# Compressed-branch cache held in operand order: no page transposes, keys and values loaded apart

### What does this kernel compute?

```python
def compress(rows, pos, w1, w2):
    Bn, L = rows.shape[:2]
    n_cmp = (L - CMP_BLOCK) // CMP_STRIDE + 1
    idx = jnp.arange(n_cmp)[:, None] * CMP_STRIDE + jnp.arange(CMP_BLOCK)[None, :]
    blocks = rows[:, idx] + pos[:, None, :]
    flat = jnp.swapaxes(blocks, 2, 3).reshape(Bn, n_cmp, N_KV_HEADS, CMP_BLOCK * HEAD_DIM)
    return jax.nn.gelu(flat @ w1) @ w2

def compress_kv(cmp_rows, lp):
    kc = rms_norm(compress(cmp_rows[..., 0, :], lp['cmp_pos'][0], lp['cmp_w1'][0], lp['cmp_w2'][0]),
                  lp['qk_norm'][1])
    vc = compress(cmp_rows[..., 1, :], lp['cmp_pos'][1], lp['cmp_w1'][1], lp['cmp_w2'][1])
    return kc, vc
...
    past_cmp = cmp_pool[page_table, layer].reshape(Bn, P, N_KV_HEADS, 2, HEAD_DIM)
    kc, vc = compress_kv(jnp.concatenate([past_cmp.astype(cmp_new.dtype), cmp_new], axis=1), lp)
```

### What does the change do?

The cache is handed to the kernel in another order, made before the launch: for a page, keys and values apart, the 128 partitions are (token parity, feature) and the 256 columns (head, token / 2 mod 8, token / 16). The products read the loaded pages directly, in runs of 8 elements; the transposes and copies stay only for the prompt. A load now brings the keys or the values of one page (128 KB, 128 rows of 1 KB), and the page number is read for each. Each half of a space has its own semaphores, and is loaded again once its own products are done. `half_in` makes TensorE wait for a half's 16 loads. The key sums of the sequence before move behind the products of the value half.

```diff
@@ -440,15 +440,15 @@
             stream_act(act, z, copy_out)
 
 
-def load_compress_pages(eng, m, io, b, odd):
+def load_compress_pages(eng, m, io, b, odd, halves=None):
 
     u = b % 2
-    for j in range(odd, NPG, 2):
-        r = eng.value_load(m.ptab[0:1, b * NPG + j:b * NPG + j + 1], min_val=0, max_val=N_PHYS - 1)
-        page = io["cache_kv_cmp"][bass.ds(r, 1)].rearrange("n l (p q) h k d -> q p (n l h k) d", q=2)
-        for r2 in range(2):
-            eng.dma_start(view(m.cmp_pages[u][(j % 2) * 64:(j % 2) * 64 + 64, j // 2, r2 * HD:], (P, 8), (1, HD)),
-                          page[r2]).then_inc(m.cmp_pages_in[odd][u], 16)
+    for kv in range(2):
+        if halves is not None:
+            eng.wait_ge(halves, 2 * (b - 2) + kv + 1)
+        for j in range(odd, NPG, 2):
+            r = eng.value_load(m.ptab[0:1, b * NPG + j:b * NPG + j + 1], min_val=0, max_val=N_PHYS - 1)
+            eng.dma_start(m.cmp_pages[u][:, kv, j, :], io["cmp_turned"][bass.ds(r, 1), kv].rearrange("n p c -> p (n c)")).then_inc(m.cmp_pages_in[odd][2 * u + kv], 16)
 
 
 def compress_weights(sp, m, io):
...
@@ -490,13 +483,16 @@
             self.kc, self.vc = m.kc_p[:], m.vc_p[:]
 
 
+FROM_PROMPT = 4 * len(HEADS_IN)
+
+
 def phase_compress(nc, m, io):
 
     kv_flat = NKV * 2 * HD
     with ExitStack() as ctx:
         sb = lambda n, sh: ctx.enter_context(nc.sbuf_tensor(n, sh, F32))
         psm = lambda n, sh: ctx.enter_context(nc.psum_tensor(n, sh, F32))
-        xT, late, pre, gel = sb("cmp_xT", [P, 4 * 8 * P]), sb("cmp_late_half", [P, 512]), sb("cmp_pre", [P, 512]), sb("cmp_gelu", [P, 512])
+        xT, late, pre, gel = sb("cmp_xT", [P, 2, 512]), sb("cmp_late_half", [P, 512]), sb("cmp_pre", [P, 512]), sb("cmp_gelu", [P, 512])
         ksq, kinv = sb("cmp_ksq", [P, 2 * NC_S]), sb("cmp_kinv", [P, 2 * NC_S])
         posb = sb("cmp_posb", [P, 1])
         hw = sb("head_work", [P, NH, HD])
@@ -522,20 +518,17 @@
             m.store(sp, dram(io["s_kv_cmp"], 0, (kv_flat, NTS), (1, kv_flat)), m.proj[:NTS, 2, O_KV:O_KV + kv_flat])
             load_compress_pages(sp, m, io, 1, 0)
             for b in range(2, NB):
-                sp.wait_ge(turned, seqs[b - 2].end)
-                load_compress_pages(sp, m, io, b, 0)
+                load_compress_pages(sp, m, io, b, 0, halves)
             sp.wait_ge(m.p_cmp_out, 32)
-            sp.wait_ge(turned, seqs[NB - 2].end)
+            sp.wait_ge(halves, 2 * NB - 2)
             for r2 in range(2):
-                sp.dma_start(view(m.cmp_pages[0][:, 0, r2 * HD:], (P, 8), (1, HD)),
+                sp.dma_start(view(m.cmp_pages[0][:, 0, 0, r2 * HD:], (P, 8), (1, HD)),
                              dram(io["p_kv_cmp"], r2 * 512, (1024, P), (HD, 8), (1, HD))).then_inc(m.p_pages_in, 16)
 
         @block.gpsimd
         def _(pool):
             for b in range(1, NB):
-                if b > 1:
-                    pool.wait_ge(turned, seqs[b - 2].end)
-                load_compress_pages(pool, m, io, b, 1)
+                load_compress_pages(pool, m, io, b, 1, halves if b > 1 else None)
 
         @block.tensor
         def _(pe):
@@ -544,34 +537,39 @@
                     pe.wait_ge((stored_v, stored_a)[n % 2], (n - 4) // 2 + 1)
                 return tps[:, n % 4, :]
 
-            def turn(q, kv):
-                for g in range(q.tiles):
-                    out = bank(q.first[kv] + g)
-                    for c in range(4):
-                        h, j = divmod(4 * g + c, q.tiles)
-                        pair = q.pages[:, j, (h * 2 + kv) * P:(h * 2 + kv + 1) * P]
-                        mm = pe.transpose(out[:, c * P:(c + 1) * P], pair, m.const("by_pair"))
-                    mm.then_inc(turned, 1)
+            def turn_prompt(kv):
+
+                out = bank(FROM_PROMPT + kv)
+                for h in range(NKV):
+                    mm = pe.transpose(out[:, h * P:(h + 1) * P], m.cmp_pages[0][:, 0, h, kv * P:(kv + 1) * P], m.const("by_pair"))
+                mm.then_inc(turned, 1)
 
             def turn_heads(q, t):
                 r = ROWS[t]
                 pe.wait_ge(pairs_ready, t + 1)
                 for g in range(4):
-                    out = bank(q.heads + g)
+                    out = bank(4 * t + g)
                     for c in range(3):
                         mm = pe.transpose(out[:, c * P:c * P + r], view(hw[:r, 2 * (3 * g + c), :], (1, P)), m.const("ident")[:r, :r])
                     mm.then_inc(turned, 1)
 
+            def half_in(s, kv):
+                if s < NB:
+                    for odd in range(2):
+                        pe.wait_ge(m.cmp_pages_in[odd][s % 2 * 2 + kv], (s // 2 + 1) * (8 * NPG))
+
             def half_blocks(s, q, kv):
-                done = q.first[kv] + q.tiles
-                pe.wait_ge(stored_v, (done + 1) // 2)
-                pe.wait_ge(stored_a, done // 2)
+                if s == PROMPT:
+                    pe.wait_ge((stored_v, stored_a)[kv], FROM_PROMPT // 2 + 1)
                 if s:
                     pe.wait_ge(summed, 2 * s - 1 + kv)
                 for rp in range(8):
-                    mov = view(xT[:, rp * 16:], (q.tiles * P, NKV), (P, q.tiles), (1, 16))
-                    mm = pe.matmul(view(zps[:, kv, :], (q.hb, NKV), (16, q.tiles), (1, 16)), m.w1[:, kv, rp, :], mov,
-                                   start=(rp == 0), stop=(rp == 7))
+                    if s == PROMPT:
+                        mov, out = view(xT[:, kv, rp * 16:], (P, NKV), (1, 16)), view(zps[:, kv, :], (16, NKV), (1, 16))
+                    else:
+                        mov = view(q.pages[:, kv, 0, rp * 8:], (64, NKV), (256, NPG), (1, 8))
+                        out = view(zps[:, kv, :], (q.hb, NKV), (8, NPG), (1, 8))
+                    mm = pe.matmul(out, m.w1[:, kv, rp, :], mov, start=(rp == 0), stop=(rp == 7))
                 mm.then_inc(halves, 1)
 
             def second_layer(s, q):
@@ -603,32 +601,29 @@
             for s, q in enumerate(seqs):
                 if s == PROMPT:
                     pe.wait_ge(m.p_pages_in, 32)
-                else:
-                    for odd in range(2):
-                        pe.wait_ge(m.cmp_pages_in[odd][s % 2], (s // 2 + 1) * (16 * NPG))
-                turn(q, 0)
+                    turn_prompt(0)
+                    turn_prompt(1)
+                half_in(s, 0)
                 half_blocks(s, q, 0)
                 if s:
                     second_layer(s - 1, seqs[s - 1])
                 if s in HEADS_IN:
                     turn_heads(q, HEADS_IN.index(s))
-                turn(q, 1)
+                half_in(s, 1)
+                half_blocks(s, q, 1)
                 if s:
                     key_sums(s - 1, seqs[s - 1])
-                half_blocks(s, q, 1)
             second_layer(NB, seqs[NB])
             key_sums(NB, seqs[NB])
 
-        def store_turned(eng, copy, q, kv, me, sem):
-            for g in range(q.tiles):
-                n = q.first[kv] + g
-                if n % 2 == me:
-                    eng.wait_ge(turned, n + 1)
-                    copy(xT[:, g * 512:(g + 1) * 512], tps[:, n % 4, :]).then_inc(sem, 1)
+        def store_prompt(eng, copy, me, sem):
+            n = FROM_PROMPT + me
+            eng.wait_ge(turned, n + 1)
+            copy(xT[:, me, :], tps[:, n % 4, :]).then_inc(sem, 1)
 
         def store_heads(eng, copy, q, t, me, sem):
             for g in range(4):
-                n = q.heads + g
+                n = 4 * t + g
                 if n % 2 == me:
                     eng.wait_ge(turned, n + 1)
                     copy(m.qkT[:, 3 * g:3 * g + 3, t * P:t * P + ROWS[t]], view(tps[:, n % 4, :], (P, 3), (1, ROWS[t]))).then_inc(sem, 1)
...
@@ -745,7 +740,8 @@
 
             act.wait_ge(pos_ready, 1)
             for s, q in enumerate(seqs):
-                store_turned(act, act.copy, q, 0, 1, stored_a)
+                if s == PROMPT:
+                    store_prompt(act, act.copy, 1, stored_a)
                 if s:
                     gelus(s - 1, seqs[s - 1])
                 move_half(s, q, 0)
@@ -753,13 +749,12 @@
                     values(s - 1, seqs[s - 1])
                 if s in HEADS_IN:
                     store_heads(act, act.copy, q, HEADS_IN.index(s), 1, stored_a)
-                store_turned(act, act.copy, q, 1, 1, stored_a)
+                move_half(s, q, 1)
                 if s:
                     root(s - 1, seqs[s - 1])
                 if s == 2:
                     for t in range(3):
                         head_root(t)
-                move_half(s, q, 1)
                 if s == 6:
                     for t in range(3):
                         r = ROWS[2 - t]
...
@@ -2696,9 +2691,9 @@
             pages = ctx.enter_context(ExitStack())
             sbr = lambda n, sh: pages.enter_context(nc.sbuf_tensor(n, sh, F32, side="right"))
             m.w1, m.w2 = sbr("cmp_w1s", [P, 2, 8, P]), sbr("cmp_w2s", [P, HD])
-            m.cmp_pages = [sbr("cmp_pages0", [P, 8, 2 * NKV * 2 * HD])]
```

(19 more changed lines are left out.)

### What does the profiler show before the change?

The page is one execution under the profiler, slowest core; times in us unless marked ns, Lnnn a source line. Parts: engine busy times, 40 slices in busy tenths (PEclk is TensorE's granted clock), DMA queues, the critical chain, the costliest instruction groups (busy, mean ns, idle before and its releaser), DMA issues. The chain is left out here.

```text
span 1819.6 us, 27837 instructions
## 1 busy us (share of the span) xinstructions
PE 1524.4 (84%) x9180; PEld 1203.5 (66%) x9180; DVE 1115.0 (61%) x1633; ACT 824.2 (45%) x1064; POOL 273.1 (15%) x359
## 2 busy tenths in 40 slices
PE   3799999998976987877705389969999999999997
PEld 2799998555655774555502267757877788788785
DVE  4243432455422575655698744277888788788788
ACT  4132321343442543444300433246677577678676
POOL 0100002434200005664260000000001001001000
PEclk9899999999975668998757689979999999999998
DMA  5944447999812629998300264249999999999996
GB/s 161 227 129 144 146 122 153 171 158 165 125 34 48 210 92 186 211 212 190 69 0 4 101 201 163 96 145 356 341 352 344 346 371 354 351 367 336 359 365 244
DMA packets 326053, 370.73 MB, mean 204 GB/s; under 512 B 194614, under 2 KB 228691, under 8 KB 315619
## 3 DMA queue, kind: packets, MB, share of 16 engines
q1 hardware_dynamic: 309138, 324.04, 59.0%
q0 software_dynamic: 15696, 45.64, 10.9%
q10 hardware_dynamic: 1152, 0.26, 0.1%
HBM read 361.79 MB, written 25.24 MB: 213 GB/s over the span
## 5 line engine op out<-in xcount | busy, mean ns | idle before, releaser
L154 DVE TENSOR_TENSOR w_low<-w_raw,w_high 128x2048 fp32r<-128x2048 f32 x212 | 484.0, 2290 | 134.3 <-ACT w_high L150 133.9
L150 ACT CAST w_high<-w_raw 128x2048 fp32r<-128x2048 f32 x212 | 404.4, 1911 | 197.2 <-PE ex_Y L161 63.0
L159 PE MATMUL ex_A<-w_high,ex_XT_high 128*128 128x512 f32 x512 | 205.8, 402 | 3.5 <-DVE ex_XT L2540 3.4
L160 PE MATMUL ex_A<-w_low,ex_XT_high 128*128 128x512 f32 x512 | 203.7, 398 | 0.0
L161 PE MATMUL ex_A<-w_high,ex_XT 128*128 128x512 f32 x512 | 203.5, 397 | 0.0
L159 PE MATMUL proj_acc<-w_in_high,hT_high 128*128 128x296 f32 x448 | 135.7, 303 | 15.5 <-DVE w_in_low L154 15.5
L450 POOL DMA_DIRECT2D cmp_pages<-in_cache_kv_cmp x128 | 87.3, 686 | 391.1 <-issue 391.1
L160 PE MATMUL proj_acc<-w_in_low,hT_high 128*128 128x296 f32 x448 | 135.8, 303 | 0.0
L161 PE MATMUL proj_acc<-w_in_high,hT_low 128*128 128x296 f32 x448 | 135.5, 302 | 0.0
L573 PE MATMUL cmp_zps<-cmp_xT,cmp_w1s 128*128 128x512 f32 (+1 forms) x288 | 119.2, 569 | 10.3 <-DVE cmp_xT L627 6.7
L154 DVE TENSOR_TENSOR w_in_low<-w_in_slot,w_in_high 128x1184 fp32r<-128x1184 f32 x56 | 76.5, 1390 | 83.6 <-ACT w_in_high L150 83.6
(11 more groups left out here) (521 smaller groups left out, 2711.9 us busy)
## 6 DMA issues: line engine op xcount, KB each, us to landing
w_raw<-in_expert_w SPq DMA_DIRECT2D x196, 1024.0 KB, 6.5
w_in_slot<-in_w_in SPq DMA_DIRECT2D x56, 592.0 KB, 4.8
cmp_pages<-in_cache_kv_cmp POOLq DMA_DIRECT2D x128, 128.0 KB, 7.8
cmp_pages<-in_cache_kv_cmp SPq DMA_DIRECT2D x128, 128.0 KB, 6.8
w_raw<-in_w_out SPq DMA_DIRECT2D x16, 1024.0 KB, 7.3
sel_k_rows<-in_cache_kv_sel POOLq DMA_DIRECT2D x64, 128.0 KB, 3.8
sel_k_rows<-in_cache_kv_sel SPq DMA_DIRECT2D x64, 128.0 KB
sel_v_rows<-in_cache_kv_sel SPq DMA_DIRECT2D x64, 128.0 KB, 3.7
```

Source lines behind the costliest of these rows:

```text
L150: return copy(high.bitcast(F32R), x)
L154: return dve.tensor_tensor(low.bitcast(F32R), x, high, ALU.subtract)
L159: pe.matmul(out, r(a_high), r(b_high), start=start, stop=False)
L160: pe.matmul(out, r(a_high), r(b_low), start=False, stop=False)
```

### How long did it take before?

| | |
|---|---|
| median of 3 runs | 1813.88 us (1813.74 to 1819.1) |
| profiled execution | 1821.29 us, span 1819.6 us |
| TensorE busy, 400:420 / 420:440 us | 18.21 / 19.01 us of 20.00 |
| VectorE busy, the same | 15.17 / 8.42 us |
| granted clock, the same | 1.00 / 1.00 |
| DMA, the same | 149 / 145 GB/s |
| VectorE and ScalarE copies to `cmp_xT` | 44.2 and 38.0 us |
| granted clock, 500:520 / 520:540 / 540:560 us | 1.00 / 0.67 / 0.50 |

### What was predicted before the run?

TensorE was taken to bound the stage; eight sequences at 8.7 us less each give 70 us, the removed work less waits that stay 75. Forecast 1742 us, range 1731 to 1768; faster 0.94, slower 0.04.

### Faster or slower?

The edit saved 2.4% of the run time.

The changed kernel takes 1772.43 us (median of 4 runs, 1770.13 to 1775.43), the kernel before on the same chip 1816.49 us (4 runs, 1813.74 to 1819.53): ratio 0.976, 95% interval 0.973 to 0.978. That is 44 us less, where 72 were forecast, and above the range of the prediction. The profiled execution took 1770.13 us, with a span of 1768.2 us; the profiled one of before lies at the slow end of its runs, so the two traces stand 51 us apart and the medians 44.

The account below looks back on a forecast made before the run.

Parts of the forecast that it names:

- The bound: Cached-page stage, 308 to 528 us: TensorE bounds it, 93% busy at nearly full clock; VectorE and ScalarE not the limit.
- What goes: Eight sequences: 512 page transposes (66 us) and their waits go; 17.3 us a sequence against 26, 70 to 75 us saved.
- The loads: Page loads keep up, at 242 GB/s; GpSimd's 16 take 14 to 17 us, closest to becoming the new bound.
- Shorter runs: Products reading runs of 8 elements: if that doubled their 0.44 us each, time near 1855 us; any slowdown 0.04.
- What follows the stage: After the stage, from the prompt's turn at 528 us: starts earlier and is otherwise untouched; no size given.

### Why was the prediction wrong?

**The main cause.** The change took off what it was meant to take off, and gave about 28 us back, because it also moved the key sums of the sequence before (TensorE's sums of squared keys, for the key norm) behind the value products, and ScalarE's root of them with it. Root, reciprocal, key norm and head work (VectorE making the queries and keys of this launch's tokens ready for the attention that follows) then came late, and the addition of the value halves stood behind them all in VectorE's order, with only 7.0 us of products to cover them. With only the key sums and the root put back ahead of the value products the kernel took 1743.6 us, against 1772.4 as changed and 1742 forecast. Of the 28.8 us between them, the traces place 20.2 in the eight sequences (158.2 to 138.0 us) and 7.2 in the tail behind them, the prompt's part of the branch (26.0 to 18.8); those two traces stand 26.3 us apart, and in the second the stage began 1.0 us later. The late key sums do not do it alone: with them left late, and only the head work moved ahead of the key norm, no sequence waited for its gelu and the kernel took 1747.4 us.

**The bound: right before the change, wrong after it.** The prediction read TensorE as 93% busy, called VectorE and ScalarE "not the limit", and made a sequence's time out of TensorE's own work and some gaps, with no wait for the other two. By busy time they are not the limit, before or after. But a sequence also has a chain across the engines: value products, addition, gelu, second layer. In the kernel before, the transposes of the next sequence and its key products lay between the two ends of that chain, and no sequence waited for a gelu. The change removes the transposes, so the cover shrinks to one set of products, and lengthens the chain by the late key sums. The diff showed the move of the key sums; the prediction counted them as work of TensorE (they take 0.6 us) and did not ask who waits for them. This is the step that failed: the wait for the gelu was put at nothing, and it came to 13.7 us in the eight sequences, with 12.4 more by the clock. The trace shows the price of VectorE's order: in sequence 2 the value halves were ready to be added at 358.55 us and were added at 367.51, behind a key norm and head work that nobody waited for so soon. The Trainium skill says of ScalarE and VectorE ("TensorE: Matmul & The Clock Gate", section "Architectural detail: the array is 16× 32×32, not 1× 128×128") that they take their instructions strictly in order; this trace agrees.

**What goes: right.** The 512 transposes and the waits at their copies left the trace. The forecast had 17.3 us left for a sequence where 26 had gone. In the changed kernel a sequence takes 16.0 us where no gelu is waited for and 24 to 25 where one is, behind head pairs. With key sums and root put back the eight took 138.0 us, 17.3 each, 74.9 less than in the kernel before where the forecast had 70 to 75. So this sum fits a kernel without the wait, in the whole: the 1.35 us that it left for key sums and gaps named neither the head transposes nor the waits of 0.98 us for the key squares, and had room for them.

**The clock: left out.** The prediction has no term for it. The waits for the gelu are 13.7 us in sequences 1 to 4. Each lets the granted clock fall to its lower level, and the work behind it runs slow: the transposes of the heads 2.82 us in place of 1.53, the second layer's value part up to 1.97 in place of 1.10. With these waits filled by products that nobody uses, the eight sequences took 145.8 us in place of 158.2, 12.4 less, though the gelu came no sooner. The Trainium skill describes this in "TensorE: Matmul & The Clock Gate", section "HAM oscillation — how this bites in real kernels": a kernel whose matrix engine idles between bursts, there for DMA, starts each burst at the lower clock, and so pays more than the idle time. The traces here agree, with a wait on another engine in place of a DMA (clock 0.50 in 370 to 375 us, behind 365 to 370 us with 1.23 us of work).

**The loads: right for this kernel, but nearly the next bound.** The prediction had the loads keep up, with GpSimd's issue the closest to a new bound. TensorE never waited for a page in the changed kernel. The DMA engines give some 230 GB/s at a busy share of 0.78, where the pages in 256-byte pieces gave 130 to 175 at shares of 0.85 to 1.20. GpSimd's instruction became shorter (537 ns, before 683), but with a page number read for every load it issues one in 1.15 us, 18.4 us for 16, not 14 to 17: the prediction went from 1.73 us for two loads on one page number, and what it allowed for reading the number each time was too little. SyncE's 16 loads at the end of the projection take 17.3 us as before (17.1), although its load instruction fell from 603 to 333 ns; fewer pieces did not make its issue faster. When VectorE's head work was moved ahead of the key norm and the waits for the gelu went, the products did begin to wait, up to 2.01 us, for pages by the times of the loads (the profile names no releaser), and the last value products ended at 442.2 us, about where GpSimd's pace of 1.15 us a load puts them.

**Shorter runs: no cost, as assumed.** Eight products in runs of 8 elements take 7.03 to 7.13 us at the full clock, and in runs of 16 took 7.11. The way to slower that the prediction named, products of twice the length, did not come.

**What follows the stage: wrong at its seam.** "Starts earlier and is otherwise untouched" holds from the prompt attention on. But the tail, in which the prompt goes through the branch, grew from 18.1 to 26.0 us. The prompt's copy on VectorE now stands behind a key norm and an addition that come later, 4.9 us of waiting where there were 1.7, and after it all runs at the lower clock: the prompt's first products took 3.68 us in place of 2.00. In the kernel before the clock fell in the tail too, but only behind these products. Turning and copying the prompt earlier gave 3.6 us of the tail back, and putting the key sums back 7.2.

### What carries over to other kernels?

When work is taken off the engine that bounds a stage, list the chains of the other engines that ran under it, and hold each against the cover that is left; busy shares do not show them. A small instruction that releases a chain on other engines belongs as early as its inputs allow, however little its own time: 0.6 us of key sums, put with their root behind 7 us of products, cost 28 us here. And an in-order queue delays what is ready by what is not, so what others wait for goes ahead of what may wait.

### What did the runs show of the hardware that was not expected?

A wait of TensorE need not be long for its clock to fall. With the head work moved ahead of the key norm, the products behind a wait of 2.01 us took 8.80 us in place of 7.03, and with the waits filled one such set took 8.83, with the granted clock at 0.66 in 410 to 415 us, behind a wait of only 0.31 us, the second layer and twelve transposes of 64 columns. Yet with the key sums put back, three of four waits of 0.98 us left the products behind them at their usual pace.

The projection, which ends before the stage, ended 3 to 5 us earlier in the five traces of kernels with the new loads (its last product done by 300.1 to 302.2 us, when the next work starts, against 304.85). GpSimd loads the first sequence's pages while the projection's weights come in, and between 60 and 70 us the core moved 306 GB/s where it moved 253. That a smaller load on the DMA engines is the reason was not tried.
